# Another home for retention's result, an earlier place for evicting turned probabilities, and half-width updates of a triangular inverse, in a two-layer hybrid encoder

**Profiler page.** How to read it: one execution, slowest core, us unless ns; L and a number is a source line. 1 busy time by engine, 2 the same in 40 slices (tenths; PEclk the granted TensorE clock), 3 DMA queues, 4 the chain that set the end, 5 groups by cost and what they waited for, 6 DMA issues and landing times.

```text
span 1535.1 us, 22543 instructions
## 1 busy us (share of the span) xinstructions
PE 1286.2 (84%) x9904; PEld 824.6 (54%) x9904; DVE 339.4 (22%) x800; ACT 223.9 (15%) x465; POOL 111.0 (7%) x83
## 2 busy tenths in 40 slices
PE   8999999999759697787689998999986767757757
PEld 7477888884326353343247668788543423314314
DVE  1255730121010110101113367510311101001012
ACT  2312211211000010000011142321111001000012
POOL 1410301000200000000002013310000000000000
PEclk9999999999979898898889999999999889888888
DMA  9633028558999999999998330195799999999995
GB/s 365 252 110 111 4 96 349 210 222 356 421 421 421 416 417 422 416 422 420 422 398 340 109 111 4 48 413 199 309 420 421 421 422 421 422 422 422 422 422 208
DMA packets 90055, 484.49 MB, mean 316 GB/s; under 512 B 4465, under 2 KB 4977, under 8 KB 40945
## 3 DMA queue, kind: packets, MB, share of 16 engines
q1 hardware_dynamic: 89968, 483.21, 77.7%
HBM read 482.15 MB, written 1.05 MB: 315 GB/s over the span
## 4 chain that ended last, share of the span: by engine, by line
PE 49%; issue 30%; DMA 16%; DVE 2%; SPq 1%; ACT 1%; PEldq 1%; PEld 1%; POOL 0%; POOLq 0%; DVEq 0%; ACTq 0%
PE bank L405 14%; DMA ring<-in_w_up 12%; PE bank L414 5%; PE bank L693 4%; DMA ring<-in_w_down 4%; PE bank L966 3%; PE bank L488 2%; PE bank L443 2%; PE bank L937 2%; PE bank L939 2%; PE bank L455 2%; PE bank L914 2%; PE bank L1005 2%; PE bank L834 1%; PE bank L511 1%
## 5 line engine op out<-in xcount | busy, mean ns | idle before, releaser
L966 PE MATMUL bank<-ring,const 128*32 128x512 f32 x1920 | 288.9, 759 | 186.1 <-DMA ring<-in_w_up 124.7
L966 PEld LDWEIGHTS bank<-ring,const 128*32 128x32 f32 x1920 | 78.1, 135 | 378.0 <-issue 377.7
L405 PE MATMUL bank<-front,ring 128*128 128x256 f32 x704 | 155.2, 380 | 0.0
L405 PEld LDWEIGHTS bank<-front,ring 128*128 128x128 f32 x704 | 133.2, 190 | 18.6 <-issue 1.0
L1459 DVE TENSOR_TENSOR small<-small,bank 128x512 f32<-128x512 f32 x16 | 11.0, 688 | 461.9 <-PE bank L966 461.9
L1464 DVE TENSOR_TENSOR xT<-xT,bank 128x512 f32<-128x512 f32 x64 | 44.0, 688 | 237.9 <-PE bank L1019 237.9
L414 PE MATMUL bank<-ring,front 128*128 128x512 f32 x192 | 83.8, 595 | 0.0
L997 PE MATMUL bank<-xT,const 128*128 128x256 f32 x320 | 73.3, 384 | 0.0
L914 PEld LDWEIGHTS bank<-const,xn 128*128 128x128 f32 x576 | 66.0, 192 | 10.6 <-issue 10.5
L997 PEld LDWEIGHTS bank<-xT,const 128*128 128x128 f32 x320 | 59.5, 190 | 20.9 <-issue 13.4
L1005 PE MATMUL bank<-ring,const 128*32 128x512 f32 x512 | 58.2, 595 | 12.6 <-ACT dsm L1746 12.6
(11 more groups left out here) (353 smaller groups left out, 1482.2 us busy)
## 6 DMA issues: line engine op xcount, KB each, us to landing
ring<-in_w_gate SPq DMA_DIRECT2D x64, 2048.0 KB, 28.6
ring<-in_w_down SPq DMA_DIRECT2D x60, 2048.0 KB, 27.0
ring<-in_w_up SPq DMA_DIRECT2D x56, 2048.0 KB, 30.2
ring<-in_w_in SPq DMA_DIRECT2D x10, 2048.0 KB, 15.1
ring<-in_w_out SPq DMA_DIRECT2D x4, 2048.0 KB, 7.9
ring<-in_mem_w_q SPq DMA_DIRECT2D x4, 2048.0 KB, 8.1
ring<-in_mem_w_o SPq DMA_DIRECT2D x4, 2048.0 KB, 23.5
ring<-in_w_down SPq DMA_DIRECT2D x8, 1024.0 KB, 22.9
```

The lines of the kernel that those rows point to most:

```text
L405: mm = pe.matmul(b[:, q * T:(q + 1) * T], w[:, ch, (f + q) * P:(f + q + 1) * P], rhsT[:, ch, :], start=ch == 0, stop=ch == DC - 1)
L966: mm = pe.matmul(bank[3 + part][e * SLOTS:(e + 1) * SLOTS, :], xg[:, ch, e * SLOTS:(e + 1) * SLOTS], w[e // 2][:, e % 2, q * DE:(q + 1) * ...
```

**Old kernel.**

| | before |
|---|---|
| median of 3 runs (lowest to highest) | 1534.47 us (1533.87 to 1534.6) |
| the profiled execution: its own time, its span | 1536.89 us, 1535.1 us |
| busy: PE, DVE, ACT, POOL | 84%, 22%, 15%, 7% |
| mean granted TensorE clock | 0.931 |
| chain that ended last | PE 49%, issue 30%, DMA 16%, DVE 2%, ACT 1% |
| DMA | 484.49 MB, mean 316 GB/s |

**Computes.**

```python
def retention_mixer(q, k, v, gate, norm_g):
    ...
    o = jnp.swapaxes(o_f + o_b, 1, 2)
    mu = jnp.mean(o, axis=-1, keepdims=True)
    var = jnp.mean(jnp.square(o - mu), axis=-1, keepdims=True)
    o = ((o - mu) * lax.rsqrt(var + EPS)).reshape(b, s, h * dh) * norm_g.astype(F32)
    o = o * jax.nn.silu(gate.astype(F32))
    return o.astype(q.dtype)

def gated_delta_direction(q, k, v, g, beta):      # chunks of 64 tokens, 4 heads, 2 directions
    ...
    lmat = jnp.where(strict, jnp.einsum('bhnid,bhnjd->bhnij', k_beta, k) * decay, 0.0)
    rhs = jnp.concatenate([v * beta[..., None], k_beta * jnp.exp(gc)[..., None]], axis=-1)
    sol = lax.linalg.triangular_solve(lmat + jnp.eye(c, dtype=F32), rhs, left_side=True, lower=True)
    u_val, w_dec = sol[..., :d], sol[..., d:]
    ...

def memory_cross_attention(hq, m, w_q, w_k, w_v, w_o):      # 4 heads of 256, 256 memory tokens
    ...
    scores = jnp.einsum('bshe,bmhe->bhsm', q, k).astype(F32) * (MEM_HEAD_DIM ** -0.5)
    p = jax.nn.softmax(scores, axis=-1).astype(v.dtype)
    o = jnp.einsum('bhsm,bmhe->bshe', p, v).reshape(b, s, D_MODEL)
    return o @ w_o

def reference(...):
    for l in range(DEPTH):      # DEPTH = 2
        ...      # four mixers beside one another on rmsnorm(x), joined by w_out
        x = x + memory_cross_attention(...)
        x = x + hierarchical_moe(...)      # 32 experts, top 2 of one group
    return rmsnorm(x, final_norm_g)
```

**Modification.** It does three things. `ret_o` and `ret_s` move from `m4` to columns 1024 to 2047 of `front`, which `qkT` leaves unused, and VectorE's wait for `yB` ahead of the inverse goes. The updates of the inverse at levels 1 to 5 are computed and subtracted on the half of the columns of each pair of 2^n-wide blocks that the level can change: the moving operand and the subtraction have 32 columns of a unit in place of 64, in strided groups of 2^n. In the memory attention TensorE turns head 0's probabilities ahead of the scores of heads 2 and 3, and ScalarE evicts the turned heads 0 and 1 behind the exponentials of heads 0 and 2.

```diff
@@ -274,8 +274,8 @@
         rot2 = m4[:, 1024:2048].rearrange("p (t k) -> p t k", t=TT)
         bqkT = m3[:, 0:1024].rearrange("p (c t) -> p c t", c=4)
         retS = xn[:, :, :].rearrange("p t (u k) -> p (t u) k", k=512)
-        ret_o = m4[:, 0:512]
-        ret_s = m4[:, 512:1024]
+        ret_o = front[:, 1024:1536]
+        ret_s = front[:, 1536:2048]
         diffT = m3[:, 1024:1536].rearrange("p (f t) -> p f t", f=2)
 
         units = lambda m: m.rearrange("p (u k) -> p u k", k=CHUNK)
@@ -347,6 +347,13 @@
         OUT_OF, MQ_OF, MO_OF, UNITS_OF = (10, 6), (12, 8), (14, 10), (16, 12)
         MIX_PARTS = [((0, 1), 0), ((0, 1), 1)] + [((2, 3), i) for i in range(4)] + [((4, 5), i) for i in range(3)] + [((0, 1), 2), ((4, 5), 3), ((0, 1), 3)]
         halves_of = (slice(0, CHUNK), slice(CHUNK, P))
+
+        def half_columns(ap, n, odd):
+
+            if len(ap.shape) == 2:
+                return ap.rearrange("p (g two b) -> p g two b", two=2, b=1 << n)[:, :, odd, :]
+            return ap.rearrange("p u (g two b) -> p u g two b", two=2, b=1 << n)[:, :, :, odd, :]
+
         last_reader_of, done_of, filled_of, gdn_read_of = ([{} for l in range(DEPTH)] for k in range(4))
         xTf, xnTf = (m[:, :, :].rearrange("p c t -> p (c t)") for m in (xT, xnT))
         by_chunk = lambda m: m.rearrange("p (c t) -> p c t", c=DC)
@@ -693,6 +700,16 @@
                             mm = pe.matmul(b[h, k * CHUNK:(k + 1) * CHUNK], lhsT[h, u, :], eye[h, :] if rhs is None else rhs[h, u, :], start=True, stop=True)
                     end(r, mm, name)
 
+                def chunk_updates(d, lhsT, rhs, n, odd, name):
+
+                    b = fill("v")
+                    for k in range(8):
+                        u = 8 * d + k
+                        for h in halves_of:
+                            mm = pe.matmul(b[h, k * 32:(k + 1) * 32].rearrange("p (g b) -> p g b", b=1 << n), lhsT[h, u, :],
+                                           half_columns(rhs[h, u, :], n, odd), start=True, stop=True)
+                    end("v", mm, name)
+
                 for d in range(2):
                     pe.wait_ge(mix.inv0_ready, d + 1)
                     chunk_products("a", d, invT, None, f"inv{d}")
@@ -708,8 +725,8 @@
                         if n > 1:
                             need(f"invT{d}")
                         if n < LEVELS - 1:
-                            chunk_products("v", d, invT, prod, f"inv{d}")
-                        chunk_products("v", d, prod, invT, f"invT{d}")
+                            chunk_updates(d, invT, prod, n, d, f"inv{d}")
+                        chunk_updates(d, prod, invT, n, 1 - d, f"invT{d}")
 
                 pe.wait_ge(mix.scaled, 4)
                 for d in range(2):
@@ -822,6 +839,7 @@
                     if n == 0:
                         pe.wait_ge(mix.summed, 2 + own_memory)
                         sums_by_token(by_chunk(xnf), "v")
+                turn_probs(1, (0,))
                 for h in (2, 3):
                     memory_scores(h)
 
@@ -835,7 +853,7 @@
                                            start=kc == 0, stop=kc == 1)
                     end("a", mm, f"attT{h}")
 
-                turn_probs(1, (0, 1))
+                turn_probs(1, (1,))
                 weighted_values(0)
                 turn_probs(1, (2,))
                 weighted_values(1)
@@ -1243,7 +1261,6 @@
                 for d in range(2):
                     b = take()
                     taken(v.tensor_tensor(lT[:, 8 * d:8 * d + 8, :], b[:, :].rearrange("p (u k) -> p u k", u=8), lT[:, 8 * d:8 * d + 8, :], ALU.mult))
-                v.wait_ge(*filled["yB"])
                 for d in range(2):
                     o = invT[:, 8 * d:8 * d + 8, :]
                     own(v.tensor_tensor(o, lT[:, 8 * d:8 * d + 8, :], again(level[:, 0, d, :], 8), ALU.mult))
@@ -1271,8 +1288,13 @@
                             if n == 1 and m is inv:
                                 v.wait_ge(*done[f"inv0{d}"])
                             b = take()
-                            o = m[:, 8 * d:8 * d + 8, :]
-                            taken(v.tensor_tensor(o, o, b[:, :].rearrange("p (u k) -> p u k", u=8), ALU.subtract))
+                            if n < LEVELS - 1:
+                                o = half_columns(m[:, 8 * d:8 * d + 8, :], n, d if m is inv else 1 - d)
+                                taken(v.tensor_tensor(o, o, b[:, 0:256].rearrange("p (u g b) -> p u g b", u=8, b=1 << n), ALU.subtract))
+                            else:
+                                at = 32 * (1 - d)
+                                o = m[:, 8 * d:8 * d + 8, at:at + 32]
+                                taken(v.tensor_tensor(o, o, b[:, 0:256].rearrange("p (u b) -> p u b", u=8), ALU.subtract))
 
                     if n == 1:
                         v.wait_ge(mix.gexp, 3)
@@ -1678,6 +1700,10 @@
                 for h in range(3):
                     b = take()
                     taken(s.mul(memQ[:, 2 * h:2 * h + 2, :], b[:, :].rearrange("p (c t) -> p c t", c=2), 256 ** -0.5))
+                def turned_probs(h):
+                    b = take()
+                    taken(s.copy(probT[:, h].rearrange("p c q -> p (c q)"), b[:, :]))
+
                 for h in range(NH):
                     s.wait_ge(mix.maxed, NH + h + 1)
                     b = bank[(done["mem_scores"][1] - NH + h) % 4]
@@ -1689,17 +1715,13 @@
                     if h == 0:
                         b = take()
                         taken(s.mul(memQ[:, 6:8, :], b[:, :].rearrange("p (c t) -> p c t", c=2), 256 ** -0.5))
-
-                def turned_probs(h):
-                    b = take()
-                    taken(s.copy(probT[:, h].rearrange("p c q -> p (c q)"), b[:, :]))
+                    if h in (0, 2):
+                        turned_probs(h // 2)
 
                 def attended(h):
                     b = take()
                     taken(s.copy(attT[:, 2 * h:2 * h + 2, :], b[:, :].rearrange("p (c t) -> p c t", c=2)))
 
-                turned_probs(0)
-                turned_probs(1)
                 attended(0)
                 turned_probs(2)
                 attended(1)
```

**Predicted.** TensorE's in-order queue was taken to bound the kernel where the change acts. Gains of 2.3 + 2 x 4.2 + 2 x 3.5 = 17.7 us, discounted to 16 us, gave 1518.5 us, range 1513.5 to 1526.

**After the run.** New time over old: 0.9918, so faster.

| | before | after |
|---|---|---|
| median of 4 runs (lowest to highest) | 1534.53 us (1533.87 to 1537.06) | 1522.65 us (1520.4 to 1524.79) |
| the profiled execution: its own time, its span | 1536.89 us, 1535.1 us | 1520.4 us, 1518.6 us |
| busy: PE, DVE, ACT, POOL | 84%, 22%, 15%, 7% | 84%, 21%, 15%, 7% |
| mean granted TensorE clock | 0.931 | 0.935 |

The ratio is 0.9918, with a 95% interval from 0.9902 to 0.9934: 11.9 us less by the medians, where 16 us were forecast.

A forecast was written before the change was run, and what follows sets the result against it.

The forecast's parts named there:

- What bounds: Where the change acts, TensorE's in-order queue sets the time; microseconds saved in mixer and memory attention reach the end.
- Retention's home: Ahead of layer 0's inverse: without VectorE's 3.57 us idle wait, products start about 2.3 us sooner; nothing in layer 1.
- The inverse: In each layer, 18 updates go from 0.93 to about 0.75 us, 3.2 us; with small waits, 4.2 us a layer.
- The small waits: In the inverse: VectorE's 0.69 us subtractions get about half as long, taking away about 1 us of waits.
- The probabilities: Memory attention: about 2 us of idle and 2 us of slow clock go, less 0.5 us displaced work: 3.5 us a layer.
- discount for new small waits: On the whole sum: 17.7 us of gains lowered to 16 us for new small waits.
- The strongest way to no gain: Inverse updates: two-element strided operands read slowly, 1.4 us instead of 0.75; 36 x 0.47 = 17 us lost, 1534 us.

The follow-up runs named there:

- the kernel with the six forms: The changed kernel plus six stretches of unused matmuls, with differing weight and moving columns, in layer 0's routing; 1572.32 us in its one run.

**Why the kernel got 12 us faster where 16 were forecast.**

The measured change is 1534.5 to 1522.65 us; 1518.5 was forecast. The main cause is the memory attention. With the turned probabilities evicted between the exponentials, and nothing else changed, the kernel took 1528.7 us against 1535.47 (ratio 0.9962), and the stretch from the first scores to the output projection fell from 26.46 to 22.75 us in both layers. The inverse's part alone brought 4.9 us by the ratio, retention's new home alone 3.1 us. These gains have intervals of about 2 us on either side and do not put the first two in order; the profiled stretches do, with 7.4 us for the memory attention against 4.5 for the inverse. The sum of the three, 13.8 us, and the whole change's 12.6 us by its ratio agree within their intervals.

- **What bounds.** The forecast took TensorE's ordered queue as the bound, and time saved in the mixers and the memory attention as time saved at the end. That held: the stretches between the changed ones kept their length to 0.01 us (`wT` to the scores 87.33 and 57.43 us, before and after), and the acted-on stretches sum to -13.7 us, with +0.8 us in the routing.
- **Retention's home: 2.3 us in layer 0, none in layer 1.** Right. With retention's result in another buffer, VectorE no longer waits for its transposes ahead of the inverse. Its idle of 3.57 us vanished, and level 1's products began 8.20 us after the scaling products instead of 10.62, so 2.4 us sooner. With this part alone the stretch from those scaling products to `wT`, a product with the finished inverse, fell by 3.0 us in layer 0 and by 0.0 us in layer 1, where VectorE's operand comes last.
- **The inverse: 4.2 us a layer.** This is the step that failed: with half of the moving columns, one update of the inverse (32 matmul instructions) was to go from "0.93 us to become about 0.75". An update still took 0.93 us. Each of its matmul instructions brings its own weights, and 64 columns of weights are loaded 29.2 ns apart on two quadrants whatever moves behind them: 7.54 us for 256 loads with 64 moving columns, 7.55 with 32, 7.55 with 32 strided, and 29 ns apart with 16 too, as long as the clock stayed at 1.00. Narrower weights and fewer moving columns together do help (17 ns with 32 of each). The forecast had taken its 22 ns from four loads at L567. They start in pairs, at 108.72 and 108.73 and then at 108.78 and 108.79 us, and the pairs stand 55 ns apart, nearly as the pairs of an update do (58 ns): four loads divided by the short time in which they start gave a rate that was not there. With the products put back to full width and only the subtractions halved, the kernel took 1523.07 us, as the changed one (1522.65), and the stretch to `wT` 37.27 us in layer 0 (37.25). The Trainium skill has this in "TensorE: Matmul & The Clock Gate", section "LDWEIGHTS (loading the stationary operand)": a load takes about its columns divided by 1.2, in ns, whatever the rows. By that rule 64 columns take 53 ns in their quadrant and 32 take 27; the runs show 58 and 34, so the order of the two is borne out, and the measured times are a little longer.
- **The small waits: 1 us a layer.** Undersized. The half-width updates alone brought 2.3 and 2.2 us a layer; since an update took as long as before, all of it is waits. In layer 0 of the changed kernel the 28 products of levels 1 to 5 take 26.2 us, from 151.32 to the transposes at 177.54, which is 28 x 0.936: no wait is left. Before, they took 28.8 us. VectorE's subtractions went from 0.69 to 0.42 us, and, ending sooner, they let its eight scalings run ahead of GpSimd's masks: 1.71 us instead of 3.85. The Trainium skill, "GPSIMD Engine Reference", section "Key points", says that GpSimd shares its SBUF interfaces with VectorE and contends with VectorE instructions that have two SBUF inputs; the scalings have two, and the traces agree: with GpSimd idle each took 0.29 us, and in the kernel before two of eight took 1.36 and 1.35 us, ending only when GpSimd's mask of 1.31 us had ended. No run moved the masks alone, so how the 2.2 us divide between shorter subtractions and this overlap stays open.
- **The probabilities: 3.5 us a layer.** Right in mechanism and size: evicting them between the exponentials took away 3.71 us, the idle time of TensorE and the slow clock behind it. The kernel with the half-width updates alone idled just as long but kept its clock and took 24.78 us: 2.03 us of idle, 1.68 us of half-speed clock. With TensorE kept busy through the idle time by matmuls of no use, the clock stayed at 1.00 and the work behind it took 7.79 us instead of 9.57. In the profiles the clock fell behind the idle time in four of six stretches, and in none of the ten in which TensorE did not idle; so the same edit is worth 2.03 or 3.71 us a layer.
- **The forecast left out the clock's other places.** The two profiled kernels whose clock fell in the memory attention of layer 0 ran its routing in 41.4 us; five others (leaving out the kernel with the six forms, which stand in its routing) took 42.2 to 43.9 us, because it fell in the routing:

```profile
324.00:326.00 2.00, 2.00 (x11) 2.00 (x11) 1.09 (x6) 1.18 (x2) 0.71 (x1) 0.50 1.01 426
```

  (a window of the changed kernel, a stretch in which TensorE does not idle). In layer 1 the clock also fell early in the inverse, in the kernel before (0.57 from 926 to 930 us) and in the changed one (0.66 from 917 to 922 us). So the 1.26 us that this stretch gained there is one draw: in profiles in which the clock did not fall in it, the stretch took 42.88 and 42.92 us with the old inverse and 40.83 with the changed one, 2.1 us less. Why the clock falls in one execution's routing and not in another's was not settled.

In sum: 2 x 3.2 us forecast for TensorE's halved updates were not there, about 2.5 us of waits more than forecast were, and about 0.8 us went to a slow clock in the routing. The forecast's 1.7 us discount for new small waits stood for none in particular, and it was luck that this discount and the larger waits made up for part of the missing 6.4 us. The strongest way to no gain, a slow read of two-element groups, did not happen: strided pairs cost nothing (7.55 against 7.55 us). Its price was also added up wrongly: at 1.4 us an update, 36 x 0.47 = 17 us are lost against the 0.93 us of the kernel before, and of the forecast's gains only 2.3 + 2 + 7 = 11.3 us remain to set against them, which gives about 1540 us and not 1534.

**What to carry to other kernels.**

Before halving a matmul's moving columns, ask what the weights cost: where each matmul loads 64 columns of its own and moves 64, the two limits are about equal, and only halving both helps. Take a rate from many instructions, not from four, and look at their starts first. Cut instead what the loop waits for: here the other engine's subtractions, worth 2.2 us a layer without one TensorE cycle less. Work that only feeds the next stage should be evicted as soon as it exists, ahead of work that is not waited for; the price of an idle gap on TensorE can be nearly twice its length (3.71 us for 2.03), as the clock may fall behind it.

**What the runs showed of the hardware.**

- TensorE's clock stood at 0.50 in a stretch of 10 us in which it was never idle, but had only 16 moving columns to each load of 64 weight columns (window 356 to 366 us in the kernel with the six forms). It had fallen 1.5 us after that form began; 22 us of 64 and 32 moving columns before it had kept 1.00. In the changed kernel's routing it fell at 323 us, behind products 1 to 36 columns wide, again without idle time. The Trainium skill, "TensorE: Matmul & The Clock Gate", section "What's actually happening", says that the clock follows how busy TensorE has been; here TensorE is shown busy for the whole stretch, so by that rule full speed was to be expected; the measurement, 0.50, stands against it.
- At half clock the weight loads slow down as well: with 16 moving columns, 64-column loads stood 53 ns apart instead of 29.
- Loads of 32 columns, with 32 moving columns, were issued 17 ns apart on two quadrants.
- A VectorE operation with two inputs in SBUF that began beside a GpSimd mask took 1.36 us instead of 0.29, until the mask had ended.
